# Side-by-side high and low rows, and a 128-byte shift of the low weight slots, in a split-fp32 matmul kernel

## Chip, cores and metric

The kernel runs on one core of one Trainium2 chip. The metric is device time in microseconds (us) of one execution; lower is better. Three runs of the kernel before took 3103.43, 3105.31 and 3105.74 us, so the median is 3105.31 us.

## What is computed

One layer (DEPTH is 1) of a hybrid recurrent decoder, for 256 prompt rows and 8 x 4 sample rows, 288 rows in all, width 2048, all in float32. Cut to what matters:

```
h = x + 0.5 * swiglu(rmsnorm(x), w_ff1_up, w_ff1_down)     # 2048 -> 2 x 5504 -> 2048
P = rmsnorm(h) @ w_in                                      # 3084 + 2320 + 2560 + 3 * 2048 columns
y_A, y_B, y_C = gated_delta(P), gla(P), rwkv7(P)           # three recurrent branches, 768 wide each
m = sum_i sigmoid(P_gate_i) * (y_i @ w_branch[i])
h = h + m @ w_out
x = h + 0.5 * swiglu(rmsnorm(h), w_ff2_up, w_ff2_down)
y = rmsnorm(x)                                             # and the new recurrent states
```

## The kernel before

**Layout.** Everything is kept transposed: 128 features on the partitions, the 288 rows (NT) along the free axis. A row of an operand is thus 288 float32 = 1152 bytes in each partition. The model width is 16 such rows (KD), the hidden layer 22 + 21 rows at a time (HALVES).

**Split matmul.** Each float32 operand is kept as the sum of a high part rounded to float32r and a low part, the rest. One tile product is three matmuls (`three`, lines 401 to 403): high weights with the high moving row, high weights with the low moving row, low weights with the high moving row. The weight load of each is an instruction of its own on TensorE (PEld in the profile).

```
w, wl = hi[:, q, col:col + P], lo[:, q, col:col + P]
pe.matmul(out, w, rh, start=start, stop=False)
pe.matmul(out, w, rl, start=False, stop=False)
return pe.matmul(out, wl, rh, start=False, stop=stop)
```

**Weight ring.** All weights stream once through a ring of four slots of 1024 float32 (4096 bytes) in each partition. For a slot, SyncE issues two DMAs into `raw`, ScalarE writes `hi` (line 568), VectorE writes `lo` = raw - hi (line 770), TensorE multiplies. ScalarE and VectorE split two slots ahead. A slot holds eight 128x128 weight blocks, each 512 bytes per partition, so it feeds 24 matmuls (18 in the branch phases, where a slot holds six blocks).

**Phases.** `plan()` lists them: up and down products of the first MLP in two halves (up00, down00, up01, down01), a small phase `low`, the columns of w_in (inC, inA, inB, gate), the branch products (brC, brA, branch), `out`, and the second MLP (up10 to down11). There are 820 slots: 344 in the up phases, 172 in the down phases, 76 in low, inC and out, 180 in inA, inB and gate, 48 in the branch phases. inA, inB, gate, brC and brA are woven by hand into the recurrent mixers, four quarter slots at a time, in one fixed order of TensorE's program; the other phases have TensorE to themselves.

**Which rows a slot reads.** In up, in, gate and out phases a slot reads four rows k = 4r to 4r + 3 of `xh` and `xl`, two blocks (six matmuls) for each k. In a down phase a slot reads one row k of `hidh` and `hidl`, in all its 24 matmuls. The branch phases read `ysplit`, which holds the high and low rows of the three branches.

**Addresses in a partition.** Tiles are laid out one after the other. Modulo 256 bytes the kernel before has: `x`, `xh`, `xl`, `raw`, `hi`, `lo`, `hidh` and `hidl` all begin at 128, `ysplit` begins at 192. A row is 1152 = 4 x 256 + 128 bytes, so row k of `xh`, `xl`, `hidh` or `hidl` begins at 128 for even k and at 0 for odd k. Slots (4096 bytes) and blocks (512 bytes) always begin at the same place modulo 256.

Of the kernel before, what the change touches and what calls it, by code (L numbers as in the profile page):

```python
# [26 lines left out]
F32R = mybir.dt.float32r  # L27
# [4 lines left out]
P = 128  # L32
D = 2048
KD = D // P
TP, NSEQ, TS = 256, 8, 4
NT = TP + NSEQ * TS
FF = 5504
FT = FF // P
HALVES = (22, 21)
# [78 lines left out]
def build(nc, i, o):  # L118
# [3 lines left out]
    with ctx:  # L122
# [16 lines left out]

        fixed = Map(base, nc.sbuf_usable_end)  # L140
        x = fixed("x", [P, KD, NT])
        xh = fixed("xh", [P, KD, NT], F32R)
        xl = fixed("xl", [P, KD, NT], F32R)
        raw = fixed("raw", [P, RING, SLOT])
        hi = fixed("hi", [P, RING, SLOT], F32R)
        lo = fixed("lo", [P, RING, SLOT], F32R)
        ident = fixed("ident", [P, P])
        ones = fixed("ones", [P, P])
# [23 lines left out]
        y_at = nc.sbuf_usable_end // 64 * 64 - 3 * BT * NT * 4  # L172

        hid = Map(arena0, y_at)
        hidh = hid("hidh", [P, HALVES[0], NT], F32R)
        hidl = hid("hidl", [P, HALVES[0], NT], F32R)
        stage = Map(arena0, nc.sbuf_usable_end)
        xrow = stage("xrow", [P, 3, D])
        prow = stage("prow", [P, 2, P])
# [25 lines left out]
        late = Map(y_at - 2 * 2 * BT * NT * 4, y_at)  # L205
        gates = [(early if k < 2 else late)(f"gates{k}", [P, 3, 2 * NT]) for k in range(4)]
        bmap = Map(arena0 + 18 * PW * 4, y_at - 2 * 3 * BT * NT * 4)
        raws = [(bmap if k < 2 else late)(f"raws{k}", [P, 2, 2 * NT]) for k in range(4)]
        gated = bmap("gatedY", [P, 2, NT])

        projA = nc.dram_tensor("projA", (P, 24, PW), F32, kind="Internal").ap()
        projB = nc.dram_tensor("projB", (P, 18, NT), F32, kind="Internal").ap()
# [103 lines left out]
        def late(name, it):  # L316

            return name in LATE_NORM and isinstance(it, int) and it == 0
# [2484 lines left out]
```

## Time and profile before

| | |
|---|---|
| median of three runs | 3105.31 us |
| span of the profiled execution, first to last instruction | 3075.3 us |
| TensorE matmul busy | 2988.4 us, 97% |
| TensorE weight load busy | 2908.2 us, 95% |
| VectorE, ScalarE, GpSimd busy | 55%, 38%, 4% |
| the three matmuls of `three` | 19,392 of 24,841 matmuls |
| idle time of TensorE ahead of line 401 on `xh` | 31.8 us |

Of the profiled execution only the span is given; what lies around it is taken as the median less the span, 3105.31 - 3075.3 = 30.0 us. Busy time of a matmul runs from its start to its modelled end and overlaps with the next one's; what a matmul costs in a dense stretch is the distance between starts, which the timeline gives to 0.01 us.

### The profile page before, as it was taken

The page shows a single profiled execution, that of the slowest core. Times are in us where ns is not written, and L with a number is a line of the kernel's source. Part 1 is how long each engine was busy: PE and PEld are TensorE (multiplying, and loading weights), DVE is VectorE, ACT ScalarE, POOL GpSimd, SP SyncE. Part 2 cuts the span into 40 slices and gives each one's busy share as a digit, 9 for nine tenths or more (in the row PEclk, how much of TensorE's full clock was granted, in tenths as well). Part 3 has the DMA queues.
Part 4 walks back from the last instruction along what each step waited for, and adds up shares of the span by engine and source line. Part 5 has one row for each costly group of instructions (what it writes and reads, how often), then busy time and mean ns, then how long its engine had stood idle before and what let it go on. Part 6 is the DMA issues. An engine that isn't in the chain of part 4 may idle for free.

```text
span 3075.3 us, 61218 instructions
## 1 busy us (share of the span) xinstructions
PE 2988.4 (97%) x24841; PEld 2908.2 (95%) x24841; DVE 1685.2 (55%) x2211; ACT 1176.5 (38%) x1561; POOL 109.6 (4%) x178
## 2 busy tenths in 40 slices
PE   8999999999989999999999999988999999999998
PEld 8999999999989889989988888988999999999998
DVE  6555445554454665656875557567465544455544
ACT  5333333333333542322363224355353333333333
POOL 1000000000200000001100001011000000000010
PEclk9999999999999999999999999999999999999999
DMA  6555555565555443334563346477555555555553
GB/s 183 164 165 165 177 157 165 164 166 174 158 141 166 141 122 96 104 106 139 162 200 101 95 127 187 130 236 265 164 155 166 165 169 166 163 165 164 164 166 112
DMA packets 598889, 482.48 MB, mean 157 GB/s; under 512 B 29010, under 2 KB 543549, under 8 KB 598365
## 3 DMA queue, kind: packets, MB, share of 16 engines
q1 hardware_dynamic: 575760, 428.45, 47.6%
q0 software_dynamic: 8592, 33.16, 3.5%
q10 hardware_dynamic: 14368, 18.43, 1.7%
q8 instruction: 129, 2.11, 0.3%
q14 instruction: 40, 0.33, 0.0%
HBM read 451.82 MB, written 28.10 MB: 156 GB/s over the span
## 4 chain that ended last, share of the span: by engine, by line
PE 85%; DVE 8%; ACT 3%; issue 2%; DMA 1%; ACTq 0%; SPq 0%; DVEq 0%
PE ps L401 26%; PE ps L402 24%; PE ps L403 24%; DVE lo L770 2%; PE ps L1169 2%; DMA raw<-in_w_branch 1%; ACT hi L568 1%; PE ps L1164 1%; DMA raw<-in_w_in 0%; PE ps L2055 0%; PE ps L1459 0%; DVE cvA L2182 0%; PE ps L554 0%; DVE raws L794 0%; DVE umC L1809 0%
## 5 line engine op out<-in xcount | busy, mean ns | idle before, releaser
L401 PE MATMUL ps<-xh,hi 128*128 128x288 f32 x4800 | 1451.7, 302 | 31.8 <-ACT kept L653 12.3
L402 PE MATMUL ps<-xl,hi 128*128 128x288 f32 x4800 | 1421.4, 296 | 0.0
L403 PE MATMUL ps<-xh,lo 128*128 128x288 f32 x4800 | 1421.1, 296 | 0.0
L770 DVE TENSOR_TENSOR lo<-raw,hi 128x1024 fp32r<-128x1024 f32 (+1 forms) x820 | 974.4, 1213 | 517.0 <-ACT hi L568 510.1
L568 ACT ACTIVATE hi<-raw 128x1024 fp32r<-128x1024 f32 (+1 forms) x820 | 833.1, 1042 | 802.7 <-PE ps L403 739.8
L401 PEld LDWEIGHTS ps<-xh,hi 128*128 128x128 f32 x4800 | 908.3, 189 | 52.6 <-issue 15.6
L402 PEld LDWEIGHTS ps<-xl,hi 128*128 128x128 f32 x4800 | 908.2, 189 | 1.3
L403 PEld LDWEIGHTS ps<-xh,lo 128*128 128x128 f32 x4800 | 908.7, 189 | 0.0
L403 PE MATMUL ps<-hidh,lo 128*128 128x288 f32 x1376 | 405.6, 295 | 0.0
L402 PE MATMUL ps<-hidl,hi 128*128 128x288 f32 x1376 | 405.1, 294 | 0.0
L401 PE MATMUL ps<-hidh,hi 128*128 128x288 f32 x1376 | 404.9, 294 | 0.0
L403 PEld LDWEIGHTS ps<-hidh,lo 128*128 128x128 f32 x1376 | 258.1, 188 | 0.0
L401 PEld LDWEIGHTS ps<-hidh,hi 128*128 128x128 f32 x1376 | 258.1, 188 | 0.0
L402 PEld LDWEIGHTS ps<-hidl,hi 128*128 128x128 f32 x1376 | 258.1, 188 | 0.0
L606 ACT ACTIVATE work<-work 128x288 f32<-128x288 f32 x86 | 38.4, 446 | 476.8 <-DVE work L815 476.8
L815 DVE TENSOR_TENSOR work<-ps,rstd 128x288 f32<-128x288 f32 x86 | 39.4, 458 | 327.6 <-PE ps L403 327.5
L653 ACT ACTIVATE kept<-ps 128x288 f32<-128x288 f32 x82 | 32.6, 408 | 198.9 <-PE ps L403 196.6
L401 PE MATMUL ps<-ysplit,hi 128*128 128x288 f32 x288 | 89.2, 310 | 18.2 <-DVE lo L770 11.5
L402 PE MATMUL ps<-ysplit,hi 128*128 128x288 f32 x288 | 85.7, 298 | 0.0
L403 PE MATMUL ps<-ysplit,lo 128*128 128x288 f32 x288 | 85.5, 297 | 0.0
L401 PEld LDWEIGHTS ps<-ysplit,hi 128*128 128x128 f32 x288 | 54.7, 190 | 24.0 <-issue 8.1
L2706 POOL TENSOR_TENSOR sqsum<-x 128x288 f32<-128x288 f32 x16 | 17.7, 1104 | 1642.1 <-DVE x L834 1641.0
(705 smaller groups left out, 1943.4 us busy)
## 6 DMA issues: line engine op xcount, KB each, us to landing
raw<-in_w_ff_up SPq DMA_DIRECT2D x688, 256.0 KB, 4.2
raw<-in_w_in SPq DMA_DIRECT2D x448, 256.0 KB, 3.1
raw<-in_w_ff_down SPq DMA_DIRECT2D x344, 256.0 KB, 3.5
raw<-in_w_out SPq DMA_DIRECT2D x64, 256.0 KB, 3.1
raw<-in_w_branch SPq DMA_DIRECT2D x48, 256.0 KB, 3.2
gatesD<-kept ACTq DMA_DIRECT2D x24, 288.0 KB, 3.6
gates<-gatesD POOLq DMA_DIRECT2D x8, 864.0 KB, 8.1
raw<-in_w_branch SPq DMA_DIRECT2D x48, 128.0 KB, 3.7
```

The costliest lines, as they stand in the source:

```text
L401: pe.matmul(out, w, rh, start=start, stop=False)
L402: pe.matmul(out, w, rl, start=False, stop=False)
L403: return pe.matmul(out, wl, rh, start=False, stop=stop)
L568: act.activation(hi[:, q, 0:wide], raw[:, q, 0:wide], ACT.Copy).then_inc(hi_ready[q], 1)
L606: act.activation(work[:, 1, :], work[:, 0, :], ACT.Silu).then_inc(gate_ready, 1)
L653: act.activation(to[:, c, 0:NT], ps[:, 6 + c, 0:NT], ACT.Copy).then_inc(done, 1)
L770: dve.tensor_tensor(lo[:, q, 0:wide], raw[:, q, 0:wide], hi[:, q, 0:wide].bitcast(F32), SUB).then_inc(lo_ready[q], 1)
L815: dve.tensor_tensor(work[:, 0, :], ps[:, g % 2 * 2, 0:NT], rstd[:, :], MUL).then_inc(sem("gate_scaled"), 1)
L1164: mm = pe.matmul(pcell(r, q, n, u), t[k][u, q, :], ident[u, u], start=True, stop=True)
L1169: mm = pe.matmul(pcell(r, q, n, u), t[l][u, q, :], t[rh][u, q, :], start=True, stop=True)
L2706: chain(pool.tensor_tensor(sqsum[:, min(k, 1), :], x[:, k, :], x[:, k, :], MUL))
```

## The change

The high and low row k of a moving operand become neighbours: `xhl` is [P, KD, 2, NT] with the high row first, `hidlh` is [P, 22, 2, NT] with the low row first. `xh`, `xl`, `hidh` and `hidl` become views of them. 128 bytes are left free ahead of `lo`, so that it and all that follows in that region begin 128 bytes further; the scratch tile `gatedY` no longer fits where it was and goes behind `raws3`. `ysplit`, `ybuf` and `merged` stay where they are. No instruction is added, removed or reordered.

```
-        xh = fixed("xh", [P, KD, NT], F32R)
-        xl = fixed("xl", [P, KD, NT], F32R)
+        xhl = fixed("xhl", [P, KD, 2, NT], F32R)
+        xh, xl = xhl[:, :, 0, :], xhl[:, :, 1, :]
         raw = fixed("raw", [P, RING, SLOT])
         hi = fixed("hi", [P, RING, SLOT], F32R)
+        fixed.at += NT * 4 % 256
         lo = fixed("lo", [P, RING, SLOT], F32R)
...
-        hidh = hid("hidh", [P, HALVES[0], NT], F32R)
-        hidl = hid("hidl", [P, HALVES[0], NT], F32R)
+        hidlh = hid("hidlh", [P, HALVES[0], 2, NT], F32R)
+        hidl, hidh = hidlh[:, :, 0, :], hidlh[:, :, 1, :]
...
-        gated = bmap("gatedY", [P, 2, NT])
+        gated = late("gatedY", [P, 2, NT])
```

Where the tiles begin modulo 256 bytes:

| | before, even k | before, odd k | after, every k |
|---|---|---|---|
| high moving row | 128 | 0 | 128 |
| low moving row | 128 | 0 | 0 |
| high weights | 128 | 128 | 128 |
| low weights | 128 | 128 | 0 |

## Rows read from the trace of the kernel before

**Rows 1.** The page: span, and busy time of the engines.
```profile
span 3075.3 us, 61218 instructions
...
PE 2988.4 (97%) x24841; PEld 2908.2 (95%) x24841; DVE 1685.2 (55%) x2211; ACT 1176.5 (38%) x1561; POOL 109.6 (4%) x178
```

**Rows 2.** Windows: busy time by engine, granted clock, DMA share, in five stretches.
```profile
core 0: us, PE busy (x) PEld busy (x) DVE busy (x) ACT busy (x) POOL busy (x), PEclk, DMA share, GB/s
2100.30:2103.10 2.80, 2.80 (x13) 2.80 (x13) 2.77 (x5) 2.38 (x2) 0.00 (x0) 0.50 1.04 382
70.00:300.00 230.00, 230.00 (x1734) 230.00 (x1733) 116.33 (x144) 86.99 (x108) 0.00 (x0) 1.00 0.59 166
301.00:441.00 140.00, 139.95 (x1056) 139.71 (x1056) 60.70 (x56) 48.41 (x48) 0.00 (x0) 1.00 0.54 166
...
1007.00:1953.00 946.00, 910.46 (x9257) 847.03 (x9256) 604.42 (x922) 356.79 (x569) 41.77 (x63) 0.98 0.44 132
2074.00:2125.00 51.00, 41.44 (x288) 39.82 (x288) 41.86 (x49) 30.31 (x32) 8.75 (x12) 0.97 0.87 302
```

**Rows 3.** Waits: engine and line, whom it waited for, us, times, longest.
```profile
ACT hi L568 <- PE ps L403: 739.8, 352, 6.9
...
PE ps L401 <- ACT kept L653: 17.3, 15, 3.1
...
PE ps L401 <- DVE lo L770: 15.8, 14, 2.9
```

**Rows 4.** Groups of instructions: counts, busy us, mean ns, idle before.
```profile
L401 PE MATMUL ps<-xh,hi 128*128 128x288 f32 x4800 | 1451.7, 302 | 31.8 <-ACT kept L653 12.3
...
L770 DVE TENSOR_TENSOR lo<-raw,hi 128x1024 fp32r<-128x1024 f32 (+1 forms) x820 | 974.4, 1213 | 517.0 <-ACT hi L568 510.1
L568 ACT ACTIVATE hi<-raw 128x1024 fp32r<-128x1024 f32 (+1 forms) x820 | 833.1, 1042 | 802.7 <-PE ps L403 739.8
```

**Rows 5.** Timeline, up phase, matmuls and weight loads: start, duration, operation.
```profile
600.41 0.29 PE L402 MATMUL ps<-xl,hi 128*128 128x288 f32 x1
600.41 0.19 PEld L403 LDWEIGHTS ps<-xh,lo 128*128 128x128 f32 x1
...
600.54 0.30 PE L403 MATMUL ps<-xh,lo 128*128 128x288 f32 x1
```

**Rows 6.** Timeline, down00: first matmuls of the slots of rows k = 8 to 12.
```profile
326.14 0.29 PE L401 MATMUL ps<-hidh,hi 128*128 128x288 f32 x1
...
329.31 0.29 PE L401 MATMUL ps<-hidh,hi 128*128 128x288 f32 x1
...
332.51 0.29 PE L401 MATMUL ps<-hidh,hi 128*128 128x288 f32 x1
...
335.66 0.30 PE L401 MATMUL ps<-hidh,hi 128*128 128x288 f32 x1
...
338.87 0.29 PE L401 MATMUL ps<-hidh,hi 128*128 128x288 f32 x1
```

**Rows 7.** Timeline, up00: first of k = 0, 1, 2 in one slot; start 18 slots later.
```profile
77.64 0.29 PE L401 MATMUL ps<-xh,hi 128*128 128x288 f32 x1
...
78.43 0.30 PE L401 MATMUL ps<-xh,hi 128*128 128x288 f32 x1
...
79.23 0.29 PE L401 MATMUL ps<-xh,hi 128*128 128x288 f32 x1
...
135.00 0.29 PE L401 MATMUL ps<-xh,hi 128*128 128x288 f32 x1
```

**Rows 8.** Timeline, branch phase: starts of two slots, three slots (54 matmuls) apart.
```profile
2076.43 0.30 PE L401 MATMUL ps<-ysplit,hi 128*128 128x288 f32 x1
...
2083.57 0.29 PE L401 MATMUL ps<-ysplit,hi 128*128 128x288 f32 x1
```

**Rows 9.** Timeline, branch phase at half clock: two matmuls, eleven apart.
```profile
2100.23 0.44 PE L403 MATMUL ps<-ysplit,lo 128*128 128x288 f32 x1
...
2102.87 0.44 PE L402 MATMUL ps<-ysplit,hi 128*128 128x288 f32 x1
```

## Prediction

> **What bounds the kernel now.** I read the busy shares first: TensorE's matmuls are busy 97% of a span of 3075.3 us and the next engine, VectorE, 55% [rows 1]. The windows by stage say where that holds: in the up and down phases TensorE is busy without a break at full granted clock, and DMA is at 0.59 and 0.54 of its time; in the woven mixers TensorE is idle 946.00 - 910.46 = 35.5 us; only the last branch phase is different, 41.44 busy of 51.00 us at a DMA share of 0.87 [rows 2]. The waits agree: ScalarE's split waits 739.8 us for the matmuls, while the matmuls wait 17.3 us and 15.8 us for their largest two releasers [rows 3]. So nearly all of the time is the number of matmuls times the distance between their starts, and only that distance can be touched by a change that moves addresses alone.
>
> The floor of that distance shows where the granted clock fell to half (1.2 GHz): 11 steps from 2100.23 to 2102.87, 0.240 us each, which is 288 columns at 1.2 GHz exactly [rows 2, 9]. At 2.4 GHz it would be 0.120 us. What is measured there is more:
>
> Down phase, where all 24 matmuls of a slot read one row k: the slots of k = 8 and 10 take 3.17 and 3.15 us, mean 3.160, or 0.1317 a matmul; those of k = 9 and 11 take 3.20 and 3.21, mean 3.205, or 0.1335 [rows 6]. Clock, sizes, weights and neighbours are the same kind of thing in all four; what differs is that the moving rows begin at 128 modulo 256 for even k and at 0 for odd k, while the weights begin at 128. This is the natural experiment in the trace.
>
> Up phase, where k changes after every six matmuls: the six of k = 0 take 0.79 us, the six of k = 1 0.80 us, and a whole slot, over 18 of them, (135.00 - 77.64) / 18 = 3.187 us [rows 7]. That is 0.004 above the mean of the two pure levels, (3.160 + 3.205) / 2 = 3.183.
>
> Branch phase, where rows begin 64 or 192 away from the weights: 54 matmuls in 7.14 us, 0.1322 each, in between [rows 8].
>
> **What is read against what.** The weight load for a matmul starts together with the matmul before it: line 403's load at 600.41, when line 402's matmul starts, and its own matmul at 600.54 [rows 5]. So the pairs that run beside each other are (high row, high weights), (low row, low weights), (high row, high weights of the next block). Before the change the difference of their beginnings modulo 256 is 0 in all three for even k and 128 for odd k. After it, it is 0 in all three for every k: 128 - 128, 0 - 0, 128 - 128. If this difference is what separates 3.160 from 3.205, every slot becomes an even one.
>
> **The sum.** (a) Up, low, inC and out phases, TensorE alone: 344 + 76 = 420 slots by 3.187 - 3.160 = 0.027 us is 11.3 us. (b) Down phases: 172 slots by 3.183 - 3.160 = 0.0225 us is 3.9 us. (c) inA, inB and gate, woven: 180 slots by 0.027 is 4.9 us at most, 0 at least, because there other engines' steps stand between TensorE's own and a shorter weave uncovers them; the idle 35.5 us in 946 say that TensorE still sets most of it, the fixed order that VectorE's and ScalarE's results are late in places. I take half, 2.4 us. (d) Branch phases, 48 slots: the high pairs stay 64 or 192 apart, the low pair changes from the one to the other, and the last of these phases waits for DMA anyway [rows 2]: 0. Together 11.3 + 3.9 + 2.4 = 17.6 us. The profiled execution's time is taken as the median, 3105.3 (span 3075.3 plus 30.0 around it), so 3105.3 - 17.6 = 3087.7 us, say 3088.
>
> **What costs nothing, and its cover.** Splitting a slot takes ScalarE 1.04 and VectorE 1.21 us [rows 4] of a slot of 3.16; neither becomes a bound if the slot loses 0.04, and DMA at a share of 0.59 would be at 0.60. If this cover were gone, a slot would be late by that 0.04. The writers of `xh`, `xl`, `hidh` and `hidl` write the same elements, two-row writes (8 pairs on each engine ahead of `out`) with a step of 2304 in place of 1152 bytes. Only the last pair lies on the path into `out`: between 0 and doubled, which by the 1.21 us of a larger VectorE operation [rows 4] is under 1.5 us; I take 0. `gatedY` moves without a new wait, 0. Lower and upper end for the whole of this: 0 and 1.5 us.
>
> **A rule that speaks against the change.** The trace has even and odd rows 0.045 us a slot apart [rows 6]. The Trainium skill (TensorE: Matmul & The Clock Gate, Part 2, step by step) says that TensorE has two independent SBUF read ports and that loading the next weights takes no read bandwidth from the running matmul; by it no placement matters, the sum would be 0 and the time 3105. The two kinds of slot in the trace do not agree with it, unless something else about odd rows makes them slow; it is rival 2.
>
> **Rivals.**
>
> 1. *Absolute place, not the difference.* Rows that begin at 128 are fast, rows at 0 slow, whatever the weights do. The four slots of [rows 6] say this just as well. Then the two matmuls with the high row are always fast and the one with the low row always slow: a slot is 3.160 + 0.045 / 3 = 3.175. Saved: (420 + 90) x 0.012 = 6.1 and 172 x 0.0075 = 1.3, so 7.4 us: 3098. For it: simplicity. Against it: the branch rows at 64 and 192 would have to lie in between by chance.
>
> 2. *No net change.* Either placement does nothing, or what is gained is paid back in changes: in the up phase four changes of class in a slot cost 0.004 us, 0.001 each [rows 6, 7]. After the change the moving class changes twice in every three matmuls, 16 times a slot, 0.016 us; on top of rival 1 (3.175) that is 3.191, against 3.187 and 3.183 now, within 4 us of now: 3105. On top of the main case it is 3.176, 3098 again.
>
> 3. *Slower.* The pair that counts is a matmul and its own weights, or a change of class makes each matmul behave as an odd one. After the change, the low row with high weights and the high row with low weights are 128 apart, two of three. With two of three slow a slot is 3.190: (420 + 90) x 0.003 + 172 x 0.0075 = 2.8 us more, 3108. With all slow, 3.205: 510 x 0.018 + 172 x 0.0225 = 13.1 us more, 3118. It decides (over 0.2%) from a slot of about 3.196 upwards. For it: before, high and low were always in the same class, so the trace never shows a mixed triple. Against it: the load of line 403 runs from 600.41 to 600.60, so 0.13 of its 0.19 us lie beside the matmul before and 0.06 beside its own [rows 5].
>
> 4. *Much faster.* The surplus over 0.120 us a matmul is 0.0117 even in even slots, 0.28 us a slot, some 200 us in all. The high row now ends where its low row begins, which nothing in the trace shows. If a tenth of that surplus went too, the time would be 20 us below the main case, 3068.
>
> **How the numbers follow.** Chances: main case 0.50 (its own range 3082 to 3093: term (c) from 0 to 4.9, 0.01 us of reading error in a slot, 1.5 us for the writers); rival 1, or the main case with paid changes, 0.17 (3098); rival 2 0.15 (3105); rival 3 0.12 (3108 to 3118); rival 4 0.06. A measurement of this kernel tells about 0.2%, 6.2 us, from no change. Faster by more than that: 0.50 + 0.06 + 0.12 of the 0.17 = 0.68. Slower: 0.12, less a small part near 3108, plus mishaps, 0.12. Same: 0.20. From 3080 to 3108 the range leaves out rival 4 and most of rival 3, under 2 in 10.
>
> **What would show it.** Right: in the down phases slots of even and odd k both take 3.16 us; an up slot takes 3.16 in place of 3.187, the two kinds of six matmuls are alike; matmul counts and the waits are as before; the branch slot stays at 2.38 us. Rival 1: up and down slots at 3.175, one start distance in three longer. Rival 2: 3.18 to 3.19. Rival 3: 3.19 to 3.205 for every k. The prediction would be wrong if starts moved by more than these levels in either direction, or if TensorE's waits in the woven stretch grew by more than the 4.9 us that its matmuls can give.

## Result, and the profile after

The changed kernel took 3072.14 us (median of 4 runs, 3064.78 to 3079.40) against 3104.37 for the kernel before (4 runs): ratio 0.9899, 95% interval 0.9876 to 0.9922, 32 us less. In a second block (e9 below), five runs against nine, it was 3070.50 against 3100.46: ratio 0.9909, interval 0.9892 to 0.9925. The forecast was 3088 with a range from 3080: right in direction, 16 us short, and outside the range. All comparisons leave out one run of the kernel before that took 3243.61 us, at a mean granted clock of 0.844.

The page of the changed kernel (line numbers are one higher): span, busy time, and its first group, to hold against [rows 1, 4].
```profile
span 3071.4 us, 61248 instructions
...
PE 2984.3 (97%) x24841; PEld 2902.4 (94%) x24841; DVE 1685.4 (55%) x2211; ACT 1177.2 (38%) x1561; POOL 110.7 (4%) x178
...
L402 PE MATMUL ps<-xhl,hi 128*128 128x288 f32 x4800 | 1444.7, 301 | 33.2 <-ACT kept L654 13.0
```
The counts of each engine are those of before, and idle time ahead of the first matmul is 33.2 against 31.8 us: no wait of any size came or went. (The total is 30 higher, all of it register operations on VectorE, which are not counted as busy.) TensorE's waits for the two lines that write the low rows are 5.8 and 3.8 us in both kernels, so the two-row writes cost nothing that can be seen. But the span is only 3.9 us shorter than the 3075.3 of [rows 1]. The reason is the clock, so the next thing to read is the row of each run with its span and granted clock. Kernel before, and the changed kernel in its two profiles:
```profile
core 0: 3075.3 us, clock 0.990
```
```profile
core 0: 3071.4 us, clock 0.982
```
```profile
core 0: 3054.9 us, clock 0.989
```
At nearly the same clock (0.990 and 0.989) the spans differ by 20.4 us. The changed kernel's first profile had a long stretch at 1.2 GHz that these two others did not have, here beside the same stretch of its second profile (windows, columns as in [rows 2]):
```profile
1857.00:1895.00 38.00, 38.00 (x154) 35.46 (x153) 20.82 (x35) 4.30 (x6) 2.67 (x3) 0.51 0.40 119
```
```profile
1857.00:1895.00 38.00, 36.43 (x249) 33.39 (x248) 30.25 (x39) 18.57 (x24) 3.55 (x4) 1.00 0.65 196
```
154 matmuls in place of 249, with TensorE busy all the time. Most of the later runs' profiles have such a stretch at about the same place, 24 to 68 us long; in the main, the longer it is, the lower is the mean granted clock of the run. In e1 (windows):
```profile
1841.00:1905.00 64.00, 64.00 (x254) 59.54 (x255) 32.27 (x56) 7.76 (x10) 4.44 (x5) 0.50 0.32 92
```
It comes with either placement: e2, whose rows lie as before, has 37.5 us of it from 1869.5 us on, and e6, whose places are those of the change, as much from 1849.6 us on.

The placement itself is read where TensorE is alone and at full clock. Timeline of the changed kernel, first matmuls of slots: in down00 those of k = 8, 9, 10 and 12, in up01 two that are 20 slots apart, in inC two that are 10 slots apart.
```profile
321.74 0.29 PE L402 MATMUL ps<-hidlh,hi 128*128 128x288 f32 x1
...
324.88 0.29 PE L402 MATMUL ps<-hidlh,hi 128*128 128x288 f32 x1
...
328.03 0.29 PE L402 MATMUL ps<-hidlh,hi 128*128 128x288 f32 x1
...
334.32 0.29 PE L402 MATMUL ps<-hidlh,hi 128*128 128x288 f32 x1
...
498.28 0.29 PE L402 MATMUL ps<-xhl,hi 128*128 128x288 f32 x1
...
561.22 0.29 PE L402 MATMUL ps<-xhl,hi 128*128 128x288 f32 x1
...
894.26 0.30 PE L402 MATMUL ps<-xhl,hi 128*128 128x288 f32 x1
...
926.26 0.30 PE L402 MATMUL ps<-xhl,hi 128*128 128x288 f32 x1
```
Down slots take 3.14 (even k) and 3.15 (odd k), 12.58 / 4 = 3.145 us on average over these four and 3.147 over the first 40 slots of the phase; before they took 3.160 and 3.205 [rows 6], and 3.180 on average over 40 slots (300.70 to 427.90). Up slots take 62.94 / 20 = 3.147, before 3.187 [rows 7]. Even and odd k are alike, as forecast, but the common level, 3.147, lies 0.013 below the even level of before. The branch slots stayed at 2.38 us, as forecast: three of them take 7.14 us in both kernels ([rows 8]; 2084.63 to 2091.77 in the changed one). And inC stands out: 32.00 / 10 = 3.200 us a slot, more than before, with the same tiles at the same addresses as in the up phases. The windows show the gain as matmuls done in the same time: 441 to 680 us into the span (up01, full clock), kernel before and changed kernel:
```profile
441.00:680.00 239.00, 239.00 (x1801) 239.00 (x1802) 121.62 (x149) 90.48 (x111) 0.00 (x0) 1.00 0.58 162
```
```profile
441.00:680.00 239.00, 239.00 (x1825) 239.00 (x1824) 121.67 (x153) 92.17 (x114) 0.00 (x0) 1.00 0.58 164
```

### The profile page after: what moved, and what is told of

Its sections match the earlier page's. It is cut to its first block, busy times and chain, and to the rows that moved or that the text cites. A ratio compares the mean times of both kernels' runs of the same rounds, so it can differ in the third digit from the quotient of the medians.

```text
span 3071.4 us, 61248 instructions
## 1 busy us (share of the span) xinstructions
PE 2984.3 (97%) x24841; PEld 2902.4 (94%) x24841; DVE 1685.4 (55%) x2211; ACT 1177.2 (38%) x1561; POOL 110.7 (4%) x178
## 4 chain that ended last, share of the span: by engine, by line
PE 84%; DVE 8%; ACT 4%; issue 2%; DMA 1%; ACTq 0%; DVEq 0%; SPq 0%
PE ps L402 25%; PE ps L403 25%; PE ps L404 24%; DVE lo L771 2%; PE ps L1170 2%; ACT hi L569 1%; PE ps L1165 1%; PE ps L2056 0%; DMA raw<-in_w_branch 0%; DVE cvA L2183 0%; DMA raw<-in_w_in 0%; PE ps L1460 0%; DMA rawsD<-kept_br 0%; PE ps L555 0%; DVE raws L795 0%
## 5 line engine op out<-in xcount | busy, mean ns | idle before, releaser
L402 PE MATMUL ps<-xhl,hi 128*128 128x288 f32 x4800 | 1444.7, 301 | 33.2 <-ACT kept L654 13.0
L403 PE MATMUL ps<-xhl,hi 128*128 128x288 f32 x4800 | 1436.7, 299 | 0.0
L404 PE MATMUL ps<-xhl,lo 128*128 128x288 f32 x4800 | 1423.6, 297 | 0.0
L402 PEld LDWEIGHTS ps<-xhl,hi 128*128 128x128 f32 x4800 | 915.2, 191 | 54.7 <-issue 15.8
L403 PEld LDWEIGHTS ps<-xhl,hi 128*128 128x128 f32 x4800 | 914.0, 190 | 1.6
L404 PEld LDWEIGHTS ps<-xhl,lo 128*128 128x128 f32 x4800 | 914.0, 190 | 0.0
L403 PE MATMUL ps<-hidlh,hi 128*128 128x288 f32 x1376 | 408.7, 297 | 0.0
L404 PE MATMUL ps<-hidlh,lo 128*128 128x288 f32 x1376 | 403.9, 293 | 0.0
L402 PE MATMUL ps<-hidlh,hi 128*128 128x288 f32 x1376 | 402.5, 292 | 0.0
L402 PEld LDWEIGHTS ps<-hidlh,hi 128*128 128x128 f32 x1376 | 258.7, 188 | 0.0
L404 PEld LDWEIGHTS ps<-hidlh,lo 128*128 128x128 f32 x1376 | 258.5, 188 | 0.0
L403 PEld LDWEIGHTS ps<-hidlh,hi 128*128 128x128 f32 x1376 | 258.0, 188 | 0.0
```

## Experiments

In what follows a row or weight block is called "0 off" or "128 off" by the difference of its beginning modulo 256 to the high weights. All levels are microseconds per slot of 24 matmuls, from starts of first matmuls at a granted clock of 1.00. e3 to e8 and e10 to e12 ran once each, with their profile, so they are read by their levels and not by their times. Kernel before, up01, two slots 20 apart, as the reference (63.73 / 20 = 3.187):
```profile
504.68 0.29 PE L401 MATMUL ps<-xh,hi 128*128 128x288 f32 x1
...
568.41 0.29 PE L401 MATMUL ps<-xh,hi 128*128 128x288 f32 x1
```

**e1: side-by-side rows alone.** The change without
```
-        fixed.at += NT * 4 % 256
```


> The rows lie side by side as in the change, but the low weight slots stay where they were. Levels are read in dense stretches, per slot of 24 matmuls: before 3.160 (even row) and 3.205 (odd row), 3.187 in up phases; changed kernel 3.147 everywhere there. Theory 1 (the difference modulo 256 between the moving row and the weights loaded beside it decides): in up phases the low row with the low weights is now 128 apart, one pair of three: about 3.147 + 0.045/3 to 2/3 = 3.16 to 3.18 for every k; in down phases the high rows begin at 0 and the low rows at 128, weights at 128, so two pairs of three are apart: 3.18 to 3.20. Theory 2 (only where the moving row begins counts, 128 fast, 0 slow): up phases as in the changed kernel, 3.147; down phases with two of three slow, 3.18. Theory 3 (side by side alone brings all): 3.147 in both.

Timeline of e1: down00 (k = 8, 12), up01 (20 slots apart), down11 (four slots).
```profile
325.02 0.30 PE L401 MATMUL ps<-hidlh,hi 128*128 128x288 f32 x1
...
337.61 0.29 PE L401 MATMUL ps<-hidlh,hi 128*128 128x288 f32 x1
...
502.12 0.30 PE L401 MATMUL ps<-xhl,hi 128*128 128x288 f32 x1
...
565.59 0.30 PE L401 MATMUL ps<-xhl,hi 128*128 128x288 f32 x1
...
2960.69 0.30 PE L401 MATMUL ps<-hidlh,hi 128*128 128x288 f32 x1
...
2973.38 0.30 PE L401 MATMUL ps<-hidlh,hi 128*128 128x288 f32 x1
```
Up: 63.47 / 20 = 3.174, as theory 1 has it, not 3.147. Down00: 12.59 / 4 = 3.148, which theory 1 (3.18 to 3.20) and theory 2 (3.18) both miss; in down11, with the same addresses, 12.69 / 4 = 3.173. Time 3089.74 against 3100.49, ratio 0.9950 (0.9925 to 0.9976). So two of three concurrent pairs at 128 off can cost nothing: theory 1 is not the whole.

**e2: the shift of the low weights alone.** The kernel before with
```
+        fixed.at += NT * 4 % 256
         lo = fixed("lo", [P, RING, SLOT], F32R)
```
and `gatedY` moved as in the change.

> Only the low weight slots (and all behind them) move by 128 bytes; rows as before. Theory 1: in up phases even k has pairs 0, 128, 0 and odd k 128, 0, 128, three of six apart as before, but changing at every matmul: an up slot between 3.17 and 3.20; in down phases the hidden rows begin at 0 for even k and 128 for odd k: even k 128, 0, 128 apart, odd k 0, 128, 0, so odd k is the faster, the mean as before, about 3.18. Theory 2: up phases unchanged, 3.187; down phases with odd k fast (3.160) and even k slow (3.205). Neither expects a gain over 2 us.

Timeline of e2, down00, k = 8 to 11 (here even k begins at 0):
```profile
325.24 0.29 PE L402 MATMUL ps<-hidh,hi 128*128 128x288 f32 x1
...
328.42 0.29 PE L402 MATMUL ps<-hidh,hi 128*128 128x288 f32 x1
...
331.57 0.29 PE L402 MATMUL ps<-hidh,hi 128*128 128x288 f32 x1
...
334.75 0.29 PE L402 MATMUL ps<-hidh,hi 128*128 128x288 f32 x1
```
Even k 3.18, odd k 3.15; up01 from 503.04 to 566.51, 3.174. The side is as theory 1 has it; theory 2 wanted 3.205, 3.160 and 3.187. But the gain was more than the 2 us expected: 3087.69 against 3100.49, ratio 0.9964 (0.9938 to 0.9989). The levels explain some 8 us of it: 420 x 0.013 = 5.5 in the up, low, inC and out phases, and about 172 x 0.014 = 2.4 in the down phases, whose mean was to stay at 3.18 and is 3.167.

The ratios of e1 and e2 multiply to 0.9914, about the 0.9909 of the whole change, but the two halves do not simply add up to the whole. A straight line of time on granted clock through all runs that have both (28 of the kernel before, 9 of the changed one, 10 each of e1 and e2) puts e1 11 us and e2 8 us below the kernel before at equal clock, and the whole change 25 us (each within 1.5 us). The levels say the same: about 10 and 8 us against 22.5.

**e3: both weights shifted, rows as before.** It parts the place of a row from its difference to the weights.
```
+        fixed.at += NT * 4 % 256
         hi = fixed("hi", [P, RING, SLOT], F32R)
```


> High and low weight slots both move by 128 bytes, rows stay as before. This parts the difference from the place. Theory 1: in up phases odd k is now the fast one (six matmuls 0.79 us) and even k the slow one (0.80), slot 3.187 as before; in down phases the hidden rows moved along with the weights, even k still 3.160 and odd k still 3.205. Theory 2 (rows that begin at 128 are fast): up phases as before with even k fast; down phases, where even k now begins at 0, swapped: even k 3.205, odd k 3.160.

Timeline of e3, down00, k = 8, 9 and 10. Even k now begins at 0, like the weights:
```profile
325.25 0.29 PE L402 MATMUL ps<-hidh,hi 128*128 128x288 f32 x1
...
328.41 0.29 PE L402 MATMUL ps<-hidh,hi 128*128 128x288 f32 x1
...
331.61 0.29 PE L402 MATMUL ps<-hidh,hi 128*128 128x288 f32 x1
```
3.16 and 3.20, even k still fast although its place is the other one: the difference counts, the place does not. Theory 2, rival 1 of the prediction, is out. In the up phase, where odd rows are now the 0 off ones, the slot is 3.187 as expected ((567.52 - 503.79) / 20). The six matmuls of even and of odd k take 0.81 and 0.79 us in up10 (2298.22, 2299.03, 2299.82), as theory 1 has it, but 0.797 us each in up00 and up11, with the same addresses: how the excess spreads within a slot is not explained by the difference alone.

**e4: low row first in x.** All pairs of the up phases 128 off.
```
-        xh, xl = xhl[:, :, 0, :], xhl[:, :, 1, :]
+        xl, xh = xhl[:, :, 0, :], xhl[:, :, 1, :]
```


> The changed kernel with the low row ahead of the high row in x, so that high rows begin at 0 with high weights at 128 and low rows at 128 with low weights at 0: all pairs are 128 apart in up phases; down phases are those of the changed kernel. Theory 1: up slots 3.19 to 3.21 for every k, down slots 3.147. Theory 2: up slots with two of three slow, 3.175 to 3.19. Theory 3 (neighbouring rows as such): 3.147 in both.

Timeline of e4: up01, 20 slots apart.
```profile
504.42 0.29 PE L402 MATMUL ps<-xhl,hi 128*128 128x288 f32 x1
...
568.42 0.30 PE L402 MATMUL ps<-xhl,hi 128*128 128x288 f32 x1
```
64.00 / 20 = 3.200, the down slots (326.82 to 339.41) 3.148: theory 1. In the up phases neighbouring rows in the wrong order are worse than the kernel before (3.200 against 3.187).

**e5: padded hidden rows**, all 0 off, in the kernel before.
```
-        hidh = hid("hidh", [P, HALVES[0], NT], F32R)
-        hidl = hid("hidl", [P, HALVES[0], NT], F32R)
+        hidhp = hid("hidh", [P, HALVES[0], NT + 32], F32R)
+        hidlp = hid("hidl", [P, HALVES[0], NT + 32], F32R)
+        hidh, hidl = hidhp[:, :, 0:NT], hidlp[:, :, 0:NT]
```


> The kernel before with hidden rows stepped by 1280 bytes instead of 1152, so that every high and low hidden row begins at 128 modulo 256 like the weights; all else as before, and the up phases are the control (3.187). If the difference of beginnings sets the level, all down slots are even slots: 3.160 for every k, and the down phases lose 172 x 0.0225 = 3.9 us. If the side-by-side order is needed for any gain, or it is the parity of k and not the address, odd k stays at 3.205. If the low row must differ from the high row to reach 3.147, it stays at 3.160 here.

Timeline of e5, down00, k = 8, 9 and 12.
```profile
326.48 0.29 PE L402 MATMUL ps<-hidh,hi 128*128 128x288 f32 x1
...
329.64 0.29 PE L402 MATMUL ps<-hidh,hi 128*128 128x288 f32 x1
...
339.12 0.29 PE L402 MATMUL ps<-hidh,hi 128*128 128x288 f32 x1
```
12.64 / 4 = 3.160 for even and odd k: the natural experiment of [rows 6] was read rightly. Making every slot an even one is worth 3.160, and no more.

**e6: the change's places without its neighbourhood**, hidden rows in two tiles, 28 KB apart, high at 128, low at 0.
```
-        hidlh = hid("hidlh", [P, HALVES[0], 2, NT], F32R)
-        hidl, hidh = hidlh[:, :, 0, :], hidlh[:, :, 1, :]
+        hidlp = hid("hidl", [P, HALVES[0], NT + 32], F32R)
+        hid.at += 128
+        hidhp = hid("hidh", [P, HALVES[0], NT + 32], F32R)
+        hidh, hidl = hidhp[:, :, 0:NT], hidlp[:, :, 0:NT]
```


> The changed kernel, but hidden high and low rows are two tiles again, 28 KB apart, with padded rows: high rows at 128, low rows at 0, weights 128 and 0, the classes of the changed kernel without neighbouring rows. If only the places modulo 256 count: down slots 3.147 for every k. If the 0.013 us a slot beyond the even level of before (3.160 to 3.147) comes from the low row following on its high row: 3.160. Up phases are the control, 3.147.

Timeline of e6: down00, k = 8 and 12; then `out`, two slots eight apart.
```profile
321.35 0.29 PE L404 MATMUL ps<-hidh,hi 128*128 128x288 f32 x1
...
333.94 0.29 PE L404 MATMUL ps<-hidh,hi 128*128 128x288 f32 x1
...
2151.90 0.30 PE L404 MATMUL ps<-xhl,hi 128*128 128x288 f32 x1
...
2177.50 0.30 PE L404 MATMUL ps<-xhl,hi 128*128 128x288 f32 x1
```
12.59 / 4 = 3.148: that rows are neighbours counts for nothing, only their places modulo 256 do. Against e5 the low row and the low weights are 128 further, and that is the 0.013 the forecast did not have. In `out` this run has 25.60 / 8 = 3.200, where the changed kernel, with the same x tiles, has 3.147 (2159.62 to 2184.79, eight slots).

**e7, e8, e12: finer places.** The change with x rows 64, 32 or 96 bytes further and hidden rows as much back (192, 224, 160 further). For e7:
```
+        fixed.at += 64
         xhl = fixed("xhl", [P, KD, 2, NT], F32R)
         xh, xl = xhl[:, :, 0, :], xhl[:, :, 1, :]
+        fixed.at += 192
         raw = fixed("raw", [P, RING, SLOT])
...
+        hid.at += 192
         hidlh = hid("hidlh", [P, HALVES[0], 2, NT], F32R)
```
What was expected of e7, of e8 and of e12, in this order:


> The changed kernel with all rows of x 64 bytes further against the weights, and all hidden rows 64 bytes back. If the cost grows with the distance of the beginnings modulo 256: up and down slots both between 3.147 (0 off) and 3.20 (128 off), 3.16 to 3.18, about as the branch phases, whose rows are 64 or 192 off, have 18/24 of 3.172. If only the halves of 256 bytes count: 3.147 on one side or both. Were one side below 3.147 there would be a better placement than the change's.

> The same with 32 bytes in place of 64: x rows 32 further, hidden rows 32 back. Growing with distance: 3.15 to 3.165 in both. A best place beside 0 would show as a slot under 3.147 in one of the two.

> The changed kernel with x rows 96 bytes further and hidden rows 96 bytes back against the weights. So far 0 off gives slots of 3.147, 32 off 3.200, 64 off 3.183 and 3.173, 128 off 3.199. If the change sits in the best of the 32-byte places, both levels lie between 3.16 and 3.21; a level under 3.147 in either phase would be a better place than the change's.

Timeline of e8: down00 (k = 8, 12), up01 (20 slots apart).
```profile
326.61 0.30 PE L405 MATMUL ps<-hidlh,hi 128*128 128x288 f32 x1
...
339.41 0.30 PE L405 MATMUL ps<-hidlh,hi 128*128 128x288 f32 x1
...
506.11 0.30 PE L405 MATMUL ps<-xhl,hi 128*128 128x288 f32 x1
...
570.11 0.30 PE L405 MATMUL ps<-xhl,hi 128*128 128x288 f32 x1
```
32 off: 3.200 in both, where 3.15 to 3.165 was expected. 64 off (e7): down 324.74 to 337.43, 3.173; up 502.94 to 566.59, 3.183. 96 off (e12): down 327.29 to 340.09 and up01 506.80 to 570.80 (20 slots), 3.200 in both. The cost does not grow with distance; of the places tried, in steps of 32 bytes, 0 off is the best. The starts of e8 in down00 are evenly 0.133 apart, as in inC of the changed kernel, whose addresses also have a level of 3.147. With one profile each, these runs do not say whether their places have a faster level too; they show only that none of their up and down phases reached it.

**e9: the change again**, five rounds.

> The changed kernel once more, timed beside the kernel before, each run with its granted clock. If the placement gives about 21 us in the dense phases (420 x 0.040 + 172 x 0.036 = 23.0, less 2 in inC) and 2 to 5 in the woven ones, runs of the two at equal granted clock differ by 22 to 28 us, and the rest of the measured 32 us was the draw of the clock. If the change also keeps the clock up, its runs have a higher granted clock than those of before. The profile: if the slots of 3.200 us in inC come from the addresses, inC has them again; if from how the stage is entered, they may be 3.147 here.

Ratio 0.9909, as above. Runs with equal mean granted clock: at 0.980 the kernel before took 3102.5 us (mean of 6 runs over all blocks), the changed one 3077.6 (3 runs), 24.9 less; at 0.982, 3097.9 (5) against 3074.3 (1); at 0.983, 3097.0 (3) against 3069.5 (2); at 0.984, 3094.7 against 3070.0 (1 each); at 0.985, 3088.7 against 3064.8 (1 each); at 0.989, 3079.6 (2) against 3057.4 (1). So the placement gives about 25 us (22 to 28 by the pairs of equal clock), and the straight line named under e2 says 25 as well. The changed kernel's runs had 0.980 to 0.989, those of before 0.978 to 0.990: no sign that the change raises the clock. Timeline of e9 in inC, 10 slots apart:
```profile
895.07 0.29 PE L402 MATMUL ps<-xhl,hi 128*128 128x288 f32 x1
...
926.53 0.29 PE L402 MATMUL ps<-xhl,hi 128*128 128x288 f32 x1
```
31.46 / 10 = 3.146 here, 3.200 in the first profile of the same program.

**e10, e11: another step between high and low.** Both pairs of the down phases stay 0 off, but low weights and low rows are 64 or 192 further than the high ones. For e10:
```
-        fixed.at += NT * 4 % 256
+        fixed.at += 64
...
-        hidlh = hid("hidlh", [P, HALVES[0], 2, NT], F32R)
-        hidl, hidh = hidlh[:, :, 0, :], hidlh[:, :, 1, :]
+        hidlh = hid("hidlh", [P, HALVES[0], 640], F32R)
+        hidl, hidh = hidlh[:, :, 0:NT], hidlh[:, :, 304:304+NT]
```
What was expected of e10 and of e11:

> Low weights 64 instead of 128 bytes further; low hidden rows at 64 beside high rows at 0 (counted from the high weights), so both concurrent pairs of the down phases are 0 apart and only the step between high and low is 64. If what matters is that pairs are 0 apart: down slots 3.147 to 3.160. If the step between high and low has an effect of its own: between 3.160 (step 0) and 3.147 (step 128), or better than both. In up phases the low pair is 64 apart: 3.15 to 3.18.

> The same with a step of 192 bytes: down slots 3.147 to 3.160 if pairs 0 apart decide, under 3.147 if a better step exists; up slots 3.15 to 3.18.

Timeline of e10: down00 (k = 8, 12), down01 (k = 8, 12).
```profile
326.87 0.29 PE L402 MATMUL ps<-hidlh,hi 128*128 128x288 f32 x1
...
339.74 0.29 PE L402 MATMUL ps<-hidlh,hi 128*128 128x288 f32 x1
...
736.02 0.30 PE L402 MATMUL ps<-hidlh,hi 128*128 128x288 f32 x1
...
748.68 0.30 PE L402 MATMUL ps<-hidlh,hi 128*128 128x288 f32 x1
```
12.87 / 4 = 3.218 in down00, the slowest level seen, and the same in down10; but 12.66 / 4 = 3.165 in down01, and the same in down11, with the same addresses. e11 has 3.200 in all four down phases (325.12 to 337.92 in down00). Both concurrent pairs are 0 off in them and 3.147 to 3.160 was expected, so the theory that only these pairs count has fallen. The places of a row to the weights it is multiplied with, or to the row ahead, may count too; no run parts these two. In up01, e10 has 3.187 (expected 3.15 to 3.18) and e11 3.174 (504.11 to 567.58); in `out`, which reads the same x tiles, e11 has 3.147 (2177.92 to 2203.10, eight slots).

## Why the prediction was wrong, point by point

With places in steps of 128 there are eight cases, and all eight were measured. Levels in this table are means over whole phases, which is why they differ a little from those of four slots above:

| high row / high weights | low row / low weights | low row / high row | slot | where |
|---|---|---|---|---|
| 0 | 0 | 128 | 3.147 (3.200 in inC of one profile and in `out` of e6) | the change, e6 |
| 128 | 0 | 128 | 3.147 (3.173 in down11) | e1, down |
| 0 | 128 | 0 | 3.153 | e2, down, odd k |
| 0 | 0 | 0 | 3.160 | before, even k; e5 |
| 0 | 128 | 128 | 3.173 | e1, up |
| 128 | 0 | 0 | 3.180 | e2, down, even k |
| 128 | 128 | 128 | 3.200 | e4, up |
| 128 | 128 | 0 | 3.202 | before, odd k |

**The bound.** Right. Nothing but the distance between matmul starts moved; engine work, waits and counts are as before, and the natural experiment of even and odd rows foretold that they would become alike.

**The step that failed: "every slot becomes an even one", terms (a) and (b).** Even slots of before have both pairs 0 off with high and low in the same class; the change has them 0 off in opposite classes, which no row of before showed, and that is 3.147 and not 3.160. The levels make (a) 420 x (3.187 - 3.147) = 16.8 us in place of 11.3 and (b) 172 x (3.180 - 3.147) = 5.7 in place of 3.9 (3.180 is the mean over whole down phases; the 3.183 of the prediction came from four slots). The mechanism was right that even and odd slots would become alike, and wrong that their common level is the even one of before. When inC runs at 3.200, 40 x 0.053 = 2.1 us of (a) are lost, as in the first profile. With 24.9 us at equal clock, 24.9 - 16.8 - 5.7 = 2.4 are left for the woven phases and the rest; (c) was forecast as 2.4. In the profiles at clock 0.990 and 0.989 the stretch from inA to the end of gate takes 945.4 us before (1007.85 to 1953.21) and 943.5 in e9 (997.41 to 1940.88), 1.9 less, about a quarter of the 180 x 0.040 = 7.2 us that the woven slots could give; short stretches at 1.2 GHz fall into it at other places in the two profiles, so this is rough, and that (c) was met so closely is partly luck. The main sum should have been 25 us, 3080.

**The base.** "The profiled execution's time is taken as the median, span plus 30.0" was wrong. Other runs list both: 3103.9 us of span went with 3105.69, so 1.8 us lie around it. The profiled execution of before was simply one at clock 0.990 (two others at 0.989 took 3079.2 and 3080.0), while the median belongs to about 0.979: five runs at that clock took 3104.6 to 3106.3. This did not change the sum, but it hid that runs of this kernel spread over 27 us (3079.2 to 3106.3) with the clock, more than the forecast gain. The remaining 5 to 7 us of the measured 32.2 and 30.0 fit that draw, though this is argued and not shown: a median of four to nine such runs carries several us of it. The range, whose lower end came from reading errors alone, had room neither for this nor for a level below the even one.

**Rivals.** Rival 1 (place of the row) was ruled out by e3. Rival 2 (no change): slots ran from 3.147 to 3.218 us by placement alone. The rule of the Trainium skill weighed in the prediction (TensorE: Matmul & The Clock Gate, Part 2, step by step), two independent read ports, does not agree with these levels if it is read as "placement is free". Rival 3 (slower), "the pair that counts is a matmul and its own weights": the change has two of three such pairs 128 off and is at the best level, so not as stated, but e10 and e11 say that such pairs are not irrelevant either. Rival 4's premise, the low row following on the high row, has no part in it (e6). Its 3068 lies nearer the measured 3072 than the main case does, but by luck: it wanted a tenth of the surplus over 0.120 us a matmul gone beyond the main case, 0.028 us a slot, and 0.013 went. Changes of class, priced at 0.001 each, are free or better: 16 a slot in the change, at the lowest level.

**What stays open.** Why a slot has the level it has. In the table, 128 off in the high pair or in the low pair costs 0.024 each on average over the other places ((3.147 + 3.180 + 3.200 + 3.202) / 4 = 3.182 against (3.147 + 3.153 + 3.160 + 3.173) / 4 = 3.158 for the high pair), but single cases depart from it by up to 0.02, e10 and e11 by more, and the same addresses gave two levels in e1 (3.147, 3.173), e6 and the changed kernel (3.147, 3.200), e10 (3.165, 3.218) and e11 (3.147, 3.173). So a level of the table that was seen in one profile alone, as that of e4, need not be the only one of its places. That the second level depends on how a stage is entered was only inferred: in the changed kernel it differs between two executions of one program, in e10 it goes with the phase (both down phases of 22 rows k slow, both of 21 fast); what sets it was not tried.

## What to carry to other kernels

When one engine sets the time with one kind of instruction, compare its start distances between places that differ only in addresses: a loop whose row length is an odd multiple of 128 bytes makes the experiment by itself. A level found so is a level of its own case, not the floor; a new combination has to be measured, and where it is not, the range must reach below the best level seen. Compare runs at equal granted clock before a difference of under 1% is put down to a change.

## What the hardware showed that was not expected

- The distance between dense matmuls of 288 float32r columns depends on the places of rows and weights modulo 256 bytes: 0.1311 to 0.1341 us (3.147 to 3.218 a slot) at 2.4 GHz, and not monotonically: 32 off 3.200, 64 off 3.173 and 3.183, 96 off 3.200, 128 off 3.200. At 1.2 GHz it was 0.240 [rows 9], columns over clock, with no excess.
- There are two steady patterns for one set of addresses. In inC of the changed kernel all starts are 0.133 apart and stay so for the whole stage of 40 slots; in up01 they change from one to the next and average 0.131. Timeline of the changed kernel, inC and then up01:
```profile
929.86 0.30 PE L402 MATMUL ps<-xhl,hi 128*128 128x288 f32 x1
930.00 0.30 PE L403 MATMUL ps<-xhl,hi 128*128 128x288 f32 x1
930.13 0.30 PE L404 MATMUL ps<-xhl,lo 128*128 128x288 f32 x1
```
```profile
559.90 0.29 PE L404 MATMUL ps<-xhl,lo 128*128 128x288 f32 x1
560.04 0.29 PE L402 MATMUL ps<-xhl,hi 128*128 128x288 f32 x1
560.16 0.30 PE L403 MATMUL ps<-xhl,hi 128*128 128x288 f32 x1
```
- The mean granted clock of one program varied between 0.978 and 0.990 over the runs compared, and 0.009 of it was worth 23 us (3102.5 at 0.980, 3079.6 at 0.989). What varies is above all one stretch at 1.2 GHz that begins 1830 to 1875 us into the span: 10 us long in the profile of before, 65 us in e1. In the changed kernel's first profile TensorE was busy for 9.7 of the 10.2 us at full clock ahead of its 37.5 us.
